# Squares added on GpSimd ahead of their column sums, and the causal product moved ahead of the gates' bias

## What was changed

In the recurrent layer GpSimd adds the two halves of `hsq` and TensorE sums the one tile that results; ScalarE now signals once for both halves, and GpSimd's adds stand between its `xm` tiles. In the last layer GpSimd adds the three tiles of `cq_sq` one after another, and TensorE sums one. In the gate-biased scores the two causal products come ahead of the two gate products, so that the gate products close the group.

```diff
--- before.py
+++ after.py
@@ -1125,16 +1125,17 @@
                             rows = slice(HEAD * c, HEAD * c + HEAD)
                             nc.tensor.matmul(score[:, c, 0:width], q[rows, g % 2, P * b:P * b + P], kk[rows, g % 2, 0:width],
                                              start=q is q_hi and kk is k_hi, stop=False)
+                    for c in range(2):
+                        ins = nc.tensor.matmul(score[:, c, P * b:width], table_b("identity"), table_b("causal"), start=False,
+                                               stop=is_diff(g))
                     if not is_diff(g):
 
 
                         rows = slice(0, CUM_ROWS[2] + 8)
                         for c in range(2):
-                            nc.tensor.matmul(score[:, c, 0:width], table_b("select", P, 2 * (g - DIFF_HEADS) + c, rows),
-                                             cum_parts[:, 0:width], start=False, stop=False)
-                    for c in range(2):
-                        ins = nc.tensor.matmul(score[:, c, P * b:width], table_b("identity"), table_b("causal"), start=False,
-                                               stop=True)
+                            ins = nc.tensor.matmul(score[:, c, 0:width],
+                                                   table_b("select", P, 2 * (g - DIFF_HEADS) + c, rows),
+                                                   cum_parts[:, 0:width], start=False, stop=True)
                     ins.then_inc(scored, 1)
 
                 def flip(k):
@@ -1340,7 +1341,8 @@
             sem(n) for n in ("m_rows_ready", "m_turned", "m_cols_ready", "m_low_ready"))
         m_bcast, m_negm_ready = sem("m_bcast"), sem("m_negm_ready")
         m_scored, m_masked, m_decayed, m_weighed = (sem(n) for n in ("m_scored", "m_masked", "m_decayed", "m_weighed"))
-        m_used, hm_ready, hsq_ready = sem("m_used"), sem("hm_ready"), sem("hsq_ready")
+        m_used, hm_ready = sem("m_used"), sem("hm_ready")
+        hsq_added = sem("hsq_added")
         ms_ready, m_var, m_root, m_inverse, m_spread, m_normed = (
             sem(n) for n in ("ms_ready", "m_var", "m_root", "m_inverse", "m_spread", "m_normed"))
         ya_prod, ya_half, ya_ready = sem("ya_prod"), sem("ya_half"), sem("ya_ready")
@@ -1377,10 +1379,18 @@
             nc.gpsimd.memset(m_rows[32:36, 3, :], 1.0)
             nc.gpsimd.memset(m_rows[0:4, 1, :], 0.0).then_inc(m_gate, 1)
             pool.drain()
+            def head_sum(h):
+                pool.wait_ge(d_sq, DIFF_HEADS * DEPTH + h + 1)
+                nc.gpsimd.tensor_tensor(hsq[:, 0, :], hsq[:, 0, :], hsq[:, 1, :], ALU.add).then_inc(hsq_added, 1)
+
             for t in range(KT):
                 pool.wait_ge(xm_half, t + 1)
                 nc.gpsimd.tensor_tensor(xm_lo[:, t % 2, :], tmp[:, t % 2, :], xm_hi[:, t % 2, :].bitcast(F32),
                                         ALU.subtract).then_inc(xm_ready, 1)
+                if t in (3, 5):
+                    head_sum(t // 2 - 1)
+            head_sum(2)
+            head_sum(3)
             pool_squares(FINAL + 1)
 
         @block.scalar
@@ -1475,7 +1485,8 @@
                 if h is not None:
                     for j in range(2):
                         act.wait_ge(hm_ready, 2 * h + j + 1)
-                        nc.scalar.activation(hsq[:, j, :], hm[:, j, :], ACT.Square).then_inc(hsq_ready, 1)
+                        ins = nc.scalar.activation(hsq[:, j, :], hm[:, j, :], ACT.Square)
+                    ins.then_inc(d_sq, 1)
                 h = at_head(i, 6)
                 if h is not None:
                     act.wait_ge(m_var, h + 1)
@@ -1861,11 +1872,10 @@
                 ins.then_inc(m_used, 1)
 
             def head_squares(h):
-                pe.wait_ge(hsq_ready, 2 * h + 2)
+                pe.wait_ge(hsq_added, h + 1)
                 for b in range(TB):
-                    for j in range(2):
-                        ins = nc.tensor.matmul(bank[6][:, TB + b:TB + b + 1], hsq[:, j, P * b:P * b + P], ones[:, 0:1],
-                                               start=j == 0, stop=j == 1)
+                    ins = nc.tensor.matmul(bank[6][:, TB + b:TB + b + 1], hsq[:, 0, P * b:P * b + P], ones[:, 0:1],
+                                           start=True, stop=True)
                 ins.then_inc(ms_ready, 1)
 
             def head_spread(h):
@@ -2075,7 +2085,7 @@
 
         c_part = sem("c_part")
         ckv_in, kpe_in, lat_in, lat_ready = (sem(n) for n in ("ckv_in", "kpe_in", "lat_in", "lat_ready"))
-        lat_summed, cq_squared = sem("lat_summed"), sem("cq_squared")
+        lat_summed, cq_squared, cq_added = sem("lat_summed"), sem("cq_squared"), sem("cq_added")
         kpe_squared, kpe_gained, turned_in, roped = (sem(n) for n in ("kpe_squared", "kpe_gained", "turned_in", "roped"))
         c_root, c_inverse, c_spread = sem("c_root"), sem("c_inverse"), sem("c_spread")
         ckv_norm, ckv_half, ckv_ready = sem("ckv_norm"), sem("ckv_half"), sem("ckv_ready")
@@ -2102,6 +2112,14 @@
 
         def part(kind, t):
             return C_PARTS.index((kind, t)) + 1
+
+        @block.gpsimd
+        def _(pool):
+            for t in range(1, QT):
+                pool.wait_ge(cq_squared, t + 1)
+                ins = nc.gpsimd.tensor_tensor(cq_sq[:, 0, :], cq_sq[:, 0, :], cq_sq[:, t, :], ALU.add)
+                pool.drain()
+            pool.sem_inc(cq_added, 1)
 
         @block.scalar
         def _(act):
@@ -2581,9 +2599,9 @@
                 dst = c_bank("lat", 1)
                 if step == 0:
                     pe.wait_ge(kpe_squared, 1)
-                    pe.wait_ge(cq_squared, QT)
+                    pe.wait_ge(cq_added, 1)
                 column(dst, step, step, kpe_sq)
-                ins = column(dst, TB + step, step, cq_sq[:, 0, :], cq_sq[:, 1, :], cq_sq[:, 2, :])
+                ins = column(dst, TB + step, step, cq_sq[:, 0, :])
                 if step == TB - 1:
                     ins.then_inc(lat_summed, 1)
```

## The computation

```python
# mixer, gate-biased heads: score plus cumulative log gates, then the causal mask
s_f = jnp.einsum('bhqd,bhkd->bhqk', qf, k_f).astype(jnp.float32) * scale_f
s_f = s_f + cf[..., :, None] - cum_f[..., None, :]
s_f = jnp.where(causal, s_f, -jnp.inf)
...
# recurrent layer: a norm over the 256 features of each of 4 heads
hm = rms_norm(hm.reshape(B, S, M_HEADS, M_HEAD_DIM),
              head_norm_g.reshape(M_HEADS, M_HEAD_DIM)).reshape(B, S, M_WIDTH)
...
# last layer: a norm over the 384 features of the query latent
q = (rms_norm(cq, q_norm_g) @ w_uq).reshape(B, S, C_HEADS, QK_HEAD)
```

## Baseline

| | |
|---|---|
| time, median of 3 (lowest to highest) | 2677.72 us (2677.71 to 2678.09) |
| the profiled execution, time / span | 2677.59 / 2675.7 us |
| TensorE matmul busy | 2663.5 us (100%), 12806 instructions |
| TensorE weight load busy | 2191.3 us (82%) |
| VectorE / ScalarE busy | 1391.0 us (52%) / 1001.1 us (37%) |
| GpSimd busy | 181.0 us (7%), 134 instructions |
| granted TensorE clock, mean | 1.0 of full speed |

### Profiler output for the unedited kernel

The page is one execution under the profiler, slowest core; times in us unless marked ns, Lnnn a source line. Parts: engine busy times, 40 slices in busy tenths (PEclk is TensorE's granted clock), DMA queues, the critical chain, the costliest instruction groups (busy, mean ns, idle before and its releaser), DMA issues.

```text
span 2675.7 us, 33948 instructions
## 1 busy us (share of the span) xinstructions
PE 2663.5 (100%) x12806; PEld 2191.3 (82%) x12806; DVE 1391.0 (52%) x1939; ACT 1001.1 (37%) x1560; POOL 181.0 (7%) x134
## 2 busy tenths in 40 slices
PE   8999999999999999999999999999999999999999
PEld 7888887888888888888888888888887888888887
DVE  5444258765444245443268665444245557834443
ACT  4222235444223233222145543222135553334553
POOL 0000024101000010000043111000000000010000
PEclk9999999999999999999999999999999999999999
DMA  4222233113223222322332112222322222323111
GB/s 161 94 94 100 96 102 95 56 40 102 94 95 101 94 94 96 101 94 94 102 103 79 56 57 97 99 94 95 101 80 79 79 79 91 103 96 98 58 66 59
DMA packets 70328, 239.20 MB, mean 89 GB/s; under 512 B 8528, under 2 KB 10832, under 8 KB 70224
## 3 DMA queue, kind: packets, MB, share of 16 engines
q1 hardware_dynamic: 69792, 236.91, 26.8%
q10 hardware_dynamic: 432, 0.87, 0.1%
HBM read 230.15 MB, written 2.10 MB: 87 GB/s over the span
## 4 chain that ended last, share of the span: by engine, by line
PE 97%; DVE 1%; ACT 0%; DVEq 0%; issue 0%; DMA 0%; ACTq 0%; SPq 0%
PE bank L394 22%; PE bank L396 21%; PE bank L395 21%; PE score L394 5%; PE score L395 5%; PE score L396 5%; PE flip_bank L394 2%; PE flip_bank L396 2%; PE flip_bank L395 2%; PE score L1126 1%; PE flip_bank L1148 1%; PE score L1840 1%; PE bank L2662 1%; PE score L2630 1%; PE bank L2557 1%; PE score L2634 0%
## 5 line engine op out<-in xcount | busy, mean ns | idle before, releaser
L377 DVE TENSOR_TENSOR w_lo<-w_raw,w_hi 128x1024 fp32r<-128x1024 f32 x427 | 527.2, 1236 | 545.9 <-ACT w_hi L337 534.9
L394 PE MATMUL bank<-h_hi,w_hi 128*128 128x512 f32 x1856 | 741.9, 400 | 0.5 <-DVE w_lo L377 0.5
L396 PE MATMUL bank<-h_hi,w_lo 128*128 128x512 f32 x1856 | 724.0, 390 | 0.0
L395 PE MATMUL bank<-h_lo,w_hi 128*128 128x512 f32 x1856 | 723.2, 390 | 0.0
L337 ACT ACTIVATE w_hi<-w_raw 128x1024 fp32r<-128x1024 f32 x427 | 447.9, 1051 | 426.3 <-DMA w_raw<-stream 421.1
L396 PEld LDWEIGHTS bank<-h_hi,w_lo 128*128 128x128 f32 x1856 | 348.7, 188 | 74.3
L394 PEld LDWEIGHTS bank<-h_hi,w_hi 128*128 128x128 f32 x1856 | 349.0, 188 | 72.7 <-issue 4.0
L395 PEld LDWEIGHTS bank<-h_lo,w_hi 128*128 128x128 f32 x1856 | 349.3, 188 | 70.1 <-issue 2.4
L533 ACT ACTIVATE hid_hi<-tmp 128x512 f32 (+1 forms) x88 | 55.6, 632 | 409.6 <-DVE tmp L737 409.6
L731 DVE TENSOR_TENSOR tmp<-bank,rstd 128x512 f32<-128x512 f32 x132 | 91.1, 691 | 148.4 <-PE bank L396 148.1
L394 PE MATMUL score<-h_hi,w_hi 128*128 128x512 f32 x384 | 149.5, 389 | 0.0
(11 more groups left out here) (523 smaller groups left out, 3888.6 us busy)
## 6 DMA issues: line engine op xcount, KB each, us to landing
w_raw<-stream SPq DMA_DIRECT2D x427, 512.0 KB, 3.3
tmp<-tmp SPq DMA_DIRECT2D x64, 64.0 KB, 2.0
x_tok<-x SPq DMA_DIRECT2D x4, 512.0 KB, 6.4
wx_raw<-stream SPq DMA_DIRECT2D x4, 512.0 KB, 4.7
out<-out_tok SPq DMA_DIRECT2D x8, 256.0 KB, 2.0
tmp<-qr SPq DMA_DIRECT2D x16, 64.0 KB, 2.1
tab_in_f<-tables SPq DMA_DIRECT2D x1, 704.0 KB, 10.3
cos_sin<-rope ACTq DMA_DIRECT2D x1, 512.0 KB, 4.2
```

Of the source, the lines that this page charges most:

```text
L377: nc.vector.tensor_tensor(w_lo[:, s, :], w_raw[:, s, :], w_hi[:, s, :].bitcast(F32), ALU.subtract).then_inc(lo_ready, 1)
L394: nc.tensor.matmul(dst, whi, xhi, start=start, stop=False)
L395: nc.tensor.matmul(dst, whi, xlo, start=False, stop=False)
L396: return nc.tensor.matmul(dst, wlo, xhi, start=False, stop=stop)
```

## Expected

TensorE was taken to bound the kernel, busy in 2663.5 of 2675.7 us. Terms 3.5 + 1.8 + 0.8 - 0.3 = 5.8 us took 2677.7 to 2671.9 us, range 2670.3 to 2673.8.

## Measured

About level: a run takes 0.26% less time than it did.

| | before | changed |
|---|---|---|
| time, median of 10 (lowest to highest) | 2677.72 us (2676.83 to 2678.13) | 2670.67 us (2669.83 to 2672.04) |
| ratio, 95% interval | | 0.9974 [0.9964, 0.9984] |
| profiled execution, time / span | 2677.59 / 2675.7 us | 2671.7 / 2669.9 us |

What follows compares the result with a forecast made beforehand.

Steps and rivals of the forecast that it cites:

- That TensorE sets the time there: Everywhere the change acts: TensorE bounds the kernel, so each matmul slot removed shortens the span unless the new wait ends later.
- The price of the slots: Sums of squares: halving 16 records a head saves 3.5 us over four heads; six records becoming two saves 1.8 us, last layer.
- The score order: Gate-biased scores: wide pair last hides 0.08 us, half comes back; 0.03 to 0.04 us on 24 of 32 steps, 0.8 us.
- The wait for GpSimd: Fourth head: a GpSimd add of 1.3 to 2.1 us against 1.9 us slack can stall TensorE; 0.3 us charged.
- The other side: Head four: adds slow VectorE's cuts and evacuations, TensorE waits for weights, all gain is lost, near 2683.5 us; slower 0.02.
- The price of a stall: New wait on GpSimd's add: some tenths charged as 0.3 us; a stall eating 1 us leaves the change within 0.2%.

## Review

### Why the prediction was right, and which terms were off

The forecast was 2671.9 us, 5.8 us faster, in a range of 2670.3 to 2673.8; the kernel took 2670.67 us, 7.05 us faster than 2677.72 and 0.4 us above the lower end of the range. The main cause of the gain is that TensorE, busy in 2663.5 of 2675.7 us before, has 48 weight-load-bound records fewer. With these records issued again and everything else of the change kept, the kernel took 2676.35 us: 5.68 of the 7.05 us are theirs, 5.4 us by the traces.

1. *That TensorE sets the time there, so that each slot removed counts in full.* Right. The records went from 12806 to 12758, the busy time from 2663.5 to 2656.4 us, and the traces part by 0.89 us where eight records went and by 0.45 us where four went.

2. *The price of the slots, 3.5 us in the recurrent layer and 1.8 us in the last.* Right: 3.57 and 1.79 us. It was read as the distance from the first sum to the next unit's matmul (1.70 us for 16 records, 0.68 us for 6), not as busy time: the duration shown for one record is 0.25 us, but they start 0.11 us apart. The load of 128 columns of weights stands against one moving column; the sum over two tiles loaded two sets of weights where one suffices once the tiles are added. The Trainium skill, in "TensorE: Matmul & The Clock Gate", section "LDWEIGHTS (loading the stationary operand)", gives a load as its columns over 1.2, so an estimate by that page is 107 ns. From start to start the traces agree within a few ns at a granted clock of 1.00 (1.70 us / 16 = 106 ns, and 0.893 us / 8 = 112 ns for a removed one). The record of one such load is longer, 187 to 192 ns, and at a granted clock of 0.50 the distance was 1.72 us / 8 = 215 ns, twice the page's figure.

3. *The score order, 0.8 us: with the wide gate products last in a gate-biased score, and the narrow causal ones ahead of them, the next weight load should hide.* The mechanism was right and the size too small. With the old order put back alone the kernel took 2671.72 us, 1.05 us more, and the traces show 1.1 us. A wider score gains 0.04 to 0.08 us, 0.06 in the mean, where 0.03 to 0.04 was set down. The narrow pair ahead of a 128x512 matmul left 0.08 us of its load uncovered; 0.03 us, not half of it, came back between the narrow causal pair and the gate pair. At the end of each layer 0.13 to 0.14 us is given back, a term that the forecast did not have. There TensorE waits for the softmax that the last score feeds, and this wait grew from 0.18 to 0.33 us in one layer and from 0.17 to 0.31 us in the other: TensorE reached the place earlier, and the softmax did not come earlier.

4. *The wait for GpSimd, 0.3 us charged.* Wrong: it costs nothing. The slack without the add was read rightly, 1.9 us from the end of the squares to TensorE's load (2238.44 - 2236.53 in the changed kernel). In the fourth head the add ends at 2237.90 us and TensorE loads the tile at 2238.44 us. The charge was laid on the upper end of the times of GpSimd's subtractions of the same size, 2.1 us; all four adds took 1.29 to 1.30 us. In the fourth head, where VectorE's operation began while the add was running, it was VectorE's that stretched; beside the other three adds VectorE did nothing. This and point 3 make up the gap between 5.8 us and the 6.5 us that the traces add up to. Both errors went the same way. The remaining 0.5 us of the medians lies within what runs vary by, and no trace gives it a place.

5. *The other side: adds that slow VectorE until TensorE waits, and more than all of the gain is lost.* The slowing is there in the fourth head, and harmless. VectorE's `tensor_tensor` from SBUF to SBUF beside the add took 1.39 us against 0.68. It began at 2237.06, the add ended at 2237.90, and it ended at 2238.45, 0.55 us behind it, so most of its own 0.68 us ran when the add was over. This fits what the Trainium skill says in "SBUF — State Buffer", section "SBUF: two separate sides": VectorE with two SBUF inputs and GpSimd take turns on a shared pair of ports for whole instructions. TensorE's next weights and banks were ready all the same. Even with two further adds before each signal no wait of TensorE named VectorE.

6. *The price of a stall.* The forecast priced a stall at its own length. With 0.54 us of slack none came, so the measured time does not test this; but a stall here is dearer than its length. With the signal two more adds later TensorE stood idle 2.55 us, its granted clock fell to 0.50 (1.2 GHz) for nearly 7 us in the run that left a trace, and the kernel took 2675.66 us in the median, 4.99 us more. A fall of the clock behind idleness is also what the same page on TensorE says, in the section "The HAM clock gate (the "warmup" mystery)"; the trace agrees, with its fall from 1.00 to 0.50 in the idle stretch. A forecast of a stall in a stretch of dense matmuls needs this second term.

### What to carry to other kernels

On a kernel whose TensorE never idles, a column sum over several stationary tiles costs a full weight load per tile, 0.11 us per fp32 record here, and an idle engine that adds the tiles first takes that off in full as long as its result comes before TensorE asks. Before moving such an add, measure the slack from the producer's last instruction to TensorE's load in the tightest repetition (0.54 us in the fourth head, several us in the other three), since a stall of 2.5 us cost 5 us here. Where narrow and wide products close one accumulation group, put the wide one last, so that the next full load hides behind it: 0.06 us each time.

### What the runs showed of the hardware

- A stall of TensorE can cost about twice its length. Behind 2.55 us of idleness in an otherwise full stretch, the granted clock was 0.50 for nearly 7 us, and a 128x512 matmul started 0.43 us behind the last instead of 0.23. The whole came to 4.99 us in the median of ten runs. Two of the ten show a mean clock of 1.000 and took 2 to 3 us less than the median, so in those, as far as the mean tells, the clock fell for less time or not at all.
- While GpSimd adds from SBUF to SBUF, some of VectorE's operations stretch: from 0.68 to 1.39 us for two SBUF inputs of 128x511, and from 0.17 to 1.08 us for a copy of 128x2, which is otherwise too small to matter. A copy of 128x1 beside the same add kept its 0.15 us. Which engine lost time went by which began first: the adds that VectorE's operation came to later kept their 1.29 us, and an add that started 0.20 us behind a VectorE operation of 0.68 us took 1.60 us, while that operation kept its length.
